# A decoder layer with sparse experts: token lists of 31 experts made inside the first expert's block, and the last sum moved to TensorE

## The chip, the cores and the metric

One core of a Trainium2 chip. The time is the device time of one execution in microseconds (us), given as the median of several runs. Times inside the kernel are counted from the start of the span of one profiled execution.

## The reference

One layer of 512 tokens of width 1024. The first half (a recurrent group of eight heads, a sparse attention group of eight heads, the output projection and a layer norm) is not touched. The second half is a mixture of experts, in which each token goes to 4 of 32:

```python
u = x * (1.0 + sc2) + sh2
logits = u @ w_router + b_router            # 512 x 32
top_val, top_idx = lax.top_k(logits, 4)
gates = softmax(top_val)
# for each chosen expert e of a token:
gu = u @ w_gu[e] + b_gu[e]                  # 1024 -> 2048, even columns gate, odd up
gate, up = minimum(gu[:, 0::2], 7), clip(gu[:, 1::2], -7, 7)
y = ((up + 1) * gate * sigmoid(1.702 * gate)) @ w_dn[e] + b_dn[e]
ffn = sum over the 4 experts of gates * y
x = layernorm(alpha * x + (1 + gt2) * ffn) * ln2_g + ln2_b
```

## The kernel before

Stages follow one another as blocks, in which each engine has its own program and its own in-order queue, and engines wait for each other on semaphores. All data is fp32; a matmul of fp32 shows as two records in the trace.

`route` (line 1174) does the output projection, the first layer norm, the scaled input u2 of the experts (stored to DRAM), the router logits, and then the bookkeeping. Expert weights are 12 MB each, and the experts are worked through in an order of rank by token count (`ORDER`, line 48). Ranks with many tokens have 128 rows or more, the others 64. Expert 0 is given the last rank by a constant (`tie`), and the order begins with that rank, so its weights are loaded during routing (lines 1233 to 1240). From the one-hot matrix of each token's four experts, TensorE makes with triangular and all-ones matrices the place of each token in its expert and the token count of each (1295 to 1301). VectorE turns counts into ranks by comparing all pairs (1394 to 1397), then into row offsets and overflow blocks (1399 to 1416), then into a row for each token and choice (1418 to 1431). 16 pairs of one-hot matrices (1432 to 1437), multiplied on TensorE (1304), turn this into the list of token ids per row, `ids`, cast at 1439. After that cast GpSimd gathers the rows of expert 0 (1311). VectorE goes on with the expert number of each rank, which SyncE reads to address the weights (1444 to 1451), and the column vectors that pick an expert's bias (1452 to 1458).

`experts` (line 1461) runs 18 big blocks (11 of 128 tokens, 7 of 64) and 17 small ones of 64 tokens, alternating. SyncE loads weights into one buffer of gate weights (8 chunks of 1 MB) and one of down weights (4 chunks), each chunk as soon as TensorE has released it (`gate_free`, `down_free`). Before the first block VectorE splits all biases into a high and a low part and makes the pick matrices (1916 to 1929), for which TensorE's first matmuls wait (`gate_big`, 1680 to 1689). A block is: gather u2 by ids (GpSimd), turn it (TensorE, 1629 or 1638), copy, bias and gate matmuls (1657 for 128 tokens, 1662 for 64, two halves of the columns side by side), clamped SwiGLU on VectorE and ScalarE, turn, down matmuls (1668, 1675). ScalarE copies y out of PSUM and stores it to DRAM (1809 to 1830). TensorE's order in one round m is gate_big(m), down_small(m-1), gate_small(m), down_big(m), with the turns put in between. VectorE's is h_small(m-1), x_small(m), hidden_big(m), hidden_small(m).

`finish` (line 1954) gathers for each of four tiles of 128 tokens the four y rows (1988), into eight buffers. VectorE adds them with the gate weights (2021, 2023), applies gate2 (2025) and the residual (2026), and takes the statistics (2027 to 2032). ScalarE normalises (2002), GpSimd applies ln2_g and ln2_b for three tiles (1992, 1994), VectorE for the last (2034, 2035). SyncE stores each tile (1979). TensorE has no work there:

```python
v.scalar_tensor_tensor(a, yk[:, n % NY, :], g, a, ALU.mult, ALU.add).then_inc(y_used, 1)   # x3 a tile
link(v.tensor_tensor(a, a, sh.modb[:, 3 * D:4 * D], ALU.mult))
link(v.scalar_tensor_tensor(a, sh.x_tm[:, i, :], ALPHA, a, ALU.mult, ALU.add))
```

## Time and profile before

| | us |
|---|---|
| median of 3 runs (1884.62 to 1885.64) | 1885.17 |
| the profiled execution's own time | 1878.43 |
| its span, first to last instruction | 1876.5 |
| TensorE busy | 1557.0 |
| VectorE busy | 648.5 |
| ScalarE busy | 280.8 |
| GpSimd busy | 165.2 |

Busy time is not time on the path: the share of an engine is an average over stages that have different limits. The mean granted TensorE clock is 0.913 of 2.4 GHz, and a stretch has either 0.50 (1.2 GHz) or 1.00. Of the span, 597 us lie before `route`, the expert stage ends at 1814, and `finish` is what is left.

### The profile page before, as it was taken

The page shows a single profiled execution, that of the slowest core. Times are in us where ns is not written, and L with a number is a line of the kernel's source. Part 1 is how long each engine was busy: PE and PEld are TensorE (multiplying, and loading weights), DVE is VectorE, ACT ScalarE, POOL GpSimd, SP SyncE. Part 2 cuts the span into 40 slices and gives each one's busy share as a digit, 9 for nine tenths or more (in the row PEclk, how much of TensorE's full clock was granted, in tenths as well). Part 3 has the DMA queues.
Part 4 walks back from the last instruction along what each step waited for, and adds up shares of the span by engine and source line. Part 5 has one row for each costly group of instructions (what it writes and reads, how often), then busy time and mean ns, then how long its engine had stood idle before and what let it go on. Part 6 is the DMA issues. An engine that isn't in the chain of part 4 may idle for free. (4 is left out here: it accounts for less than half of the span.)

```text
span 1876.5 us, 21937 instructions
## 1 busy us (share of the span) xinstructions
PE 1557.0 (83%) x8825; PEld 788.7 (42%) x8825; DVE 648.5 (35%) x1174; ACT 280.8 (15%) x514; POOL 165.2 (9%) x133
## 2 busy tenths in 40 slices
PE   2978809548874955999999999999999999999950
PEld 2756307347772443434333434444444444343310
DVE  5981796663344655111110111011011011101128
ACT  1323305523222010000000000000010010001001
POOL 1331000011113001000000000000000000000024
PEclk9989859869796966999999999999999999999985
DMA  9841960000002342998999999999999999998983
GB/s 348 298 163 42 216 179 1 6 19 3 3 3 89 138 145 89 373 403 323 357 418 418 371 357 418 427 418 388 412 388 374 406 389 370 418 386 320 424 314 129
DMA packets 99294, 504.00 MB, mean 269 GB/s; under 512 B 12616, under 2 KB 22517, under 8 KB 49845
## 3 DMA queue, kind: packets, MB, share of 16 engines
q1 hardware_dynamic: 81720, 464.01, 63.3%
q0 software_dynamic: 5808, 20.45, 3.1%
q10 hardware_dynamic: 11664, 18.12, 2.7%
q8 instruction: 71, 1.16, 0.2%
q14 instruction: 31, 0.25, 0.0%
HBM read 471.61 MB, written 30.93 MB: 268 GB/s over the span
## 5 line engine op out<-in xcount | busy, mean ns | idle before, releaser
L1657 PE MATMUL ps_big<-w_gu_raw,xT_big 128*128 128x512 f32 x704 | 310.2, 599 | 0.0
L1662 PE MATMUL ps_small<-w_gu_raw,xT_small 128*64 128x512 f32 x1088 | 242.3, 596 | 3.5 <-DMA w_gu_raw<-w_gu_dram 3.5
L1657 PEld LDWEIGHTS ps_big<-w_gu_raw,xT_big 128*128 128x128 f32 x704 | 132.6, 191 | 164.4 <-issue 162.8
L1887 DVE COPY hT_small<-ps_small 128x512 f32<-128x512 f32 x17 | 11.8, 692 | 476.4 <-PE ps_small L1652 476.4
L1668 PE MATMUL ps_y<-w_out_sb,hT_big 128*128 128x512 f32 x352 | 156.3, 597 | 0.0
L1662 PEld LDWEIGHTS ps_small<-w_gu_raw,xT_small 128*64 128x64 f32 x1088 | 74.6, 137 | 149.6 <-issue 138.4
L1675 PE MATMUL ps_y<-w_out_sb,hT_small 128*64 128x512 f32 x544 | 121.5, 596 | 3.4 <-DMA w_out_sb<-w_dn_dram 3.4
L1908 DVE TENSOR_SCALAR cat_tm<-ps_small 128x512 f32<-128x512 f32 x17 | 11.8, 692 | 318.9 <-PE ps_small L1662 318.9
L1662 PE MATMUL ps_big<-w_gu_raw,xT_big 128*64 128x512 f32 x448 | 99.2, 595 | 0.0
L1668 PEld LDWEIGHTS ps_y<-w_out_sb,hT_big 128*128 128x128 f32 x352 | 65.1, 190 | 78.0 <-issue 77.7
L1803 ACT ACTIVATE cat_tm<-cat_tm 128x1024 f32<-128x1024 f32 (+1 forms) x18 | 16.0, 890 | 454.2 <-DVE cat_tm L1895 454.2
L1675 PEld LDWEIGHTS ps_y<-w_out_sb,hT_small 128*64 128x64 f32 x544 | 37.1, 137 | 80.1 <-issue 72.1
L277 PE MATMUL project_bank<-uT_high,w_in_high 128*128 128x512 f32 (+1 forms) x144 | 58.8, 409 | 6.9 <-POOL w_in_low L338 6.9
L1065 POOL TENSOR_TENSOR LV<-ABT,consts_sb 128x256 f32<-128x256 f32 x40 | 29.2, 732 | 351.3 <-ACT ABT L1033 305.0
L338 POOL TENSOR_TENSOR w_in_low<-w_in_sb,w_in_high 128x1024 fp32r<-128x1024 f32 (+1 forms) x18 | 48.3, 2684 | 116.1 <-ACT w_in_high L301 116.1
L277 PE MATMUL project_bank<-uT_low,w_in_high 128*128 128x512 f32 (+1 forms) x144 | 57.0, 396 | 0.0
L277 PE MATMUL project_bank<-uT_high,w_in_low 128*128 128x512 f32 (+1 forms) x144 | 57.0, 396 | 0.0
L1593 POOL DMA_INDIRECT modb<-u_dram,ids x14 | 13.1, 938 | 494.0 <-PE ps_big L1629 494.0
L359 DVE SCALAR_TENSOR_TENSOR modb<-w_out_sb,c_act,modb 128x1024 f32<-128x1024 f32 x32 | 56.1, 1809 | 0.1
L1284 PE MATMUL route_bank<-w_out_sb,catT 128*128 128x512 f32 x128 | 55.5, 593 | 0.8 <-ACT catT L1317 0.8
L1662 PEld LDWEIGHTS ps_big<-w_gu_raw,xT_big 128*64 128x64 f32 x448 | 31.0, 137 | 59.0 <-issue 57.9
L1675 PE MATMUL ps_y<-w_out_sb,hT_big 128*64 128x512 f32 x224 | 51.8, 600 | 1.9 <-DMA w_out_sb<-w_dn_dram 1.7
(381 smaller groups left out, 1973.5 us busy)
## 6 DMA issues: line engine op xcount, KB each, us to landing
w_gu_raw<-w_gu_dram SPq DMA_DIRECT2D x256, 1024.0 KB, 12.8
w_out_sb<-w_dn_dram SPq DMA_DIRECT2D x128, 1024.0 KB, 13.0
w_out_sb<-w_ada_dram SPq DMA_DIRECT2D x48, 512.0 KB, 6.6
y_dram<-cat_tm SPq DMA_DIRECT2D x56, 256.0 KB, 4.9
y_dram<-modb ACTq DMA_DIRECT2D x11, 512.0 KB, 7.6
w_in_sb<-w_in_dram ACTq DMA_DIRECT2D x5, 1024.0 KB, 8.9
y_dram<-y_small ACTq DMA_DIRECT2D x34, 128.0 KB, 7.1
w_out_sb<-w_out_dram SPq DMA_DIRECT2D x1, 4096.0 KB, 16.2
```

The costliest lines, as they stand in the source:

```text
L277: last = pe.matmul(ps_p[j % 4][0:m, :], w[:, j % 2, c, 0:m], u[:, c, :], start=(c == 0 and w is wh and u is uh), stop=(c == KC - 1 and w i ...
L338: pool.tensor_tensor(wl[:, j % 2, :, 0:m], win[:, j // GT % WBUF, :, (j % GT) * P:(j % GT) * P + m], wh[:, j % 2, :, 0:m].bitcast(F32), AL ...
L359: v.scalar_tensor_tensor(a, ada[:, n % RING, :], c_act[:, k // 2:k // 2 + 1], a, ALU.mult, ALU.add).then_inc(ada_used, 1)
L1065: pool.tensor_tensor(LV[h][:, :, :], ABT[h][:, :, :], bc(sh.const(f"lev{n}"), NT), ALU.mult).then_inc(pool_step[h], 1)
L1284: last = pe.matmul(bank[2 + 2 * (i % 2) + q][:, :], catT[:, j, i * P:(i + 1) * P], sh.w_out[:, j, q * 512:(q + 1) * 512], start=(j == 0), ...
L1593: pool.indirect_dma_start(sh.modb[0:32 * t, 0:D], None, sh.u2_dram, bass.IndirectOffsetOnAxis(ap=at[0:32 * t, row // P:row // P + 1], axis ...
L1657: last = pe.matmul(ps[:, q, :], xT[:, n, :], wg[n][:, q * 512:(q + 1) * 512], start=False, stop=(n == NG - 1))
L1662: last = pe.matmul(ps[HB * (q % 2):HB * (q % 2) + HB, q // 2, :], xT[:, n, 0:HB], wg[n][:, q * 512:(q + 1) * 512], start=False, stop=(n == ...
L1668: last = pe.matmul(ps_y[:, q, :], hT[:, (2 * n + k) * P:(2 * n + k + 1) * P], wd[:, n, k, q * 512:(q + 1) * 512], start=False, stop=(n == ...
L1675: last = pe.matmul(ps_y[HB * q:HB * q + HB, 0, :], hT[:, at * HB:(at + 1) * HB], wd[:, n, k, q * 512:(q + 1) * 512], start=False, stop=(n ...
L1803: act.activation(sg_b[:, 0:256 * t], gt_b[:, 0:256 * t], ACT.Sigmoid, scale=SWIGLU_ALPHA).then_inc(sgb_ready, 1)
L1887: v.tensor_copy(hT_s[:, :], hT_s_ps).then_inc(hs_ready, 1)
```

## The change

In `route`, TensorE makes places from bf16 copies of the 0/1 matrices. From expert 0's column alone, four slot masks and four matmuls give `ids_first`, and the first gather reads that. Everything else of the bookkeeping moves to the start of VectorE's program in `experts`. Its matmuls are put into expert 0's gate pass, `gate_first`: one for the expert numbers behind chunk 0, eight list matmuls each behind chunks 2 and 3. SyncE waits for the expert numbers before it loads, GpSimd for the lists before it gathers. Expert 0's gate bias comes from a matmul of a row of ones with the raw bias row. The small block's x is turned behind the whole first gate pass. y is multiplied by gate2 as it leaves PSUM, on VectorE (`y_big`, `y_small`) instead of ScalarE's copy. `by_quarter` (VectorE, after block 0) lays row numbers and gate weights out so that one gather fetches, for 32 tokens, all four choices, each in a quarter of the partitions. In `finish`, 16 buffers take 16 gathers without waits. TensorE starts PSUM with alpha times x and adds, for each 32 tokens, a matmul with a 128x32 matrix of gate weights. VectorE takes statistics and both steps of the norm from PSUM. ScalarE keeps the square root, and GpSimd keeps the gathers. Stores are in halves of a tile.

```diff
+             ("own", p % N_EXP),
...
+             ("fold", p % 32 == np.arange(32)[None, :]),
...
+            pe.wait_ge(exact_ready, 2)
             pe.wait_ge(chosen_ready, 1)
             for i in range(NT):
                 for k in range(i):
-                    pe.matmul(bank[1][:, i * N_EXP:(i + 1) * N_EXP], sh.const("ones"), chosen[:, k, :], start=(k == 0), stop=False)
-                pe.matmul(bank[1][:, i * N_EXP:(i + 1) * N_EXP], sh.const("before"), chosen[:, i, :], start=(i == 0), stop=True)
+                    pe.matmul(bank[1][:, i * N_EXP:(i + 1) * N_EXP], ones_exact[:, :], chosen_exact[:, k, :], start=(k == 0), stop=False)
+                last = pe.matmul(bank[1][:, i * N_EXP:(i + 1) * N_EXP], before_exact[:, :], chosen_exact[:, i, :], start=(i == 0), stop=True)
+            last.then_inc(rank_done, 1)
             for k in range(NT):
-                last = pe.matmul(bank[1][:, NT * N_EXP:(NT + 1) * N_EXP], sh.const("ones"), chosen[:, k, :], start=(k == 0), stop=(k == NT - 1))
+                last = pe.matmul(bank[3][:, 0:N_EXP], ones_exact[:, :], chosen_exact[:, k, :], start=(k == 0), stop=(k == NT - 1))
             last.then_inc(rank_done, 1)
-            for n in range(NR):
-                pe.wait_ge(hot_ready, n + 1)
-                pe.matmul(bank[2][:, 0:UNITS], Qh[:, n % 4, :], Rh[:, n % 4, :], start=(n == 0), stop=(n == NR - 1)).then_inc(ids_done, 1)
+            for i in range(NT):
+                pe.wait_ge(first_hot, i + 1)
+                last = pe.matmul(bank[2][:, 0:1], Qf[:, i, :], sh.const("token")[:, i:i + 1], start=(i == 0), stop=(i == NT - 1))
+            last.then_inc(first_done, 1)
...
-            pool.wait_ge(ids_ready, 1)
             for k in range(2):
                 pool.wait_ge(u2_stored[k], 16 * NT // 2)
-            pool.indirect_dma_start(sh.modb[:, 0:D], None, sh.u2_dram, bass.IndirectOffsetOnAxis(ap=sh.ids[:, FIRST_UNIT:FIRST_UNIT + 1], axis=0)).then_inc(sh.xb_in, 16)
+            pool.wait_ge(ids_first_ready, 1)
+            pool.indirect_dma_start(sh.modb[:, 0:D], None, sh.u2_dram, bass.IndirectOffsetOnAxis(ap=sh.ids_first[:, 0:1], axis=0)).then_inc(sh.xb_in, 16)
...
-            v.tensor_tensor(chosen[:, :, :], tmp[:, 0, :, :], tmp[:, 1, :, :], ALU.add).then_inc(chosen_ready, 1)
+            v.tensor_tensor(chosen_exact[:, :, :], tmp[:, 0, :, :], tmp[:, 1, :, :], ALU.add).then_inc(chosen_ready, 1)
+            rt(v.tensor_tensor(chosen[:, :, :], tmp[:, 0, :, :], tmp[:, 1, :, :], ALU.add))
...
-            rt(v.tensor_copy(total, bank[1][:, NT * N_EXP:(NT + 1) * N_EXP]))
-            rt(v.scalar_tensor_tensor(key, total, float(N_EXP), sh.const("tie"), ALU.mult, ALU.add))
-            rt(v.tensor_tensor(beats, along(key, N_EXP, 1), along(key, N_EXP, 2), ALU.is_gt))
-            rt(v.tensor_reduce(rank, beats, AX.X, ALU.add))
...
+            rt(v.tensor_copy(pos[:, :, :], bank[1][:, 0:NT * N_EXP].rearrange("p (a b) -> p a b", b=N_EXP)))
+            for i in range(NT):
+                v.tensor_scalar(Qf[:, i, :], sh.const("slots"), pos[:, i, 0:1], chosen[:, i, 0:1], ALU.is_equal, ALU.mult).then_inc(first_hot, 1)
+            v.wait_ge(rank_done, 2)
+            v.tensor_copy(total[:, :], bank[3][:, 0:N_EXP])
+            v.wait_ge(first_done, 1)
+            v.tensor_copy(sh.ids_first[:, :], bank[2][:, 0:1]).then_inc(ids_first_ready, 1)
...
+            eng.wait_ge(expert_ready, 2)
...
+            sp.wait_ge(expert_ready, 2)
...
+            pool.wait_ge(ids_ready, 2)
             gather_small(0)
...
+            def gate_first():
+                pe.wait_ge(sh.expert_bias_in, 192)
+                for q in range(4):
+                    if q == 2:
+                        pe.wait_ge(xb_ready, 1)
+                    pe.matmul(ps_b[:, q, :], sh.const("ones")[0:1, :], sh.bias_raw[0:1, q * 512:(q + 1) * 512], start=True, stop=False)
+                for n in range(NG):
+                    pe.wait_ge(g_in[n], 16)
+                    last = gate_full(ps_b, xT_b, n)
+                    if n == NG - 1:
+                        last.then_inc(gb_done, 1)
+                    else:
+                        last.then_inc(g_used, 1)
+                    if n == 0:
+                        pe.wait_ge(picks_ready, 1)
+                        pe.matmul(ps_y[0:1, 0, 0:BLOCKS], sh.const("own")[0:N_EXP, 0:1], sh.chooses[0:N_EXP, :], start=True, stop=True).then_inc(at_done, 1)
+                    if n in (2, 3):
+                        for k in range((n - 2) * 8, (n - 1) * 8):
+                            pe.wait_ge(hot_ready, k + 1)
+                            pe.matmul(ps_y[:, 1, 0:UNITS], Qh[:, k % 8, :], Rh[:, k % 8, :], start=(k == 0), stop=(k == NR - 1)).then_inc(ids_done, 1)
...
-                gate_big(m, t, step[r], True, releases(2 * m), small_turns)
+                if m:
+                    gate_big(m, t, step[r], True, releases(2 * m), small_turns)
+                else:
+                    gate_first()
+                    small_turns()
...
-                act.wait_ge(yb_done, m + 1)
-                if m:
-                    act.wait_ge(yb_stored, stores_b[m])
-                act.copy(y_b[:, 0:256 * t], ps_y[:, 0:t // 2, :].rearrange("p q n -> p (q n)")).then_inc(yb_ready, 1)
                 act.wait_ge(yb_ready, m + 1)
...
-                act.wait_ge(ys_done, m + 1)
-                if m:
-                    act.wait_ge(ys_stored, m * 32)
-                act.copy(y_s[:, :], ps_y[:, 0, :]).then_inc(ys_ready, 1)
                 act.wait_ge(ys_ready, m + 1)
...
+            def y_big(m, t):
+                v.wait_ge(yb_done, m + 1)
+                if m:
+                    v.wait_ge(yb_stored, stores_b[m])
+                if t == 4:
+                    v.tensor_tensor(y_b, ps_y[:, :, :].rearrange("p q n -> p (q n)"), gate2, ALU.mult).then_inc(yb_ready, 1)
...
+            def by_quarter():
+                for k in range(TOP_E):
+                    for j in range(4):
+                        there, here = slice(32 * k, 32 * k + 32), slice(32 * j, 32 * j + 32)
+                        v.tensor_copy(sh.gate_q[there, :, j], sh.gate[here, :, k]).then_inc(spread, 1)
+                        v.tensor_copy(sh.rows_q[there, :, j], sh.rows[here, k, :])
+                v.wait_ge(spread, 4 * TOP_E)
+                v.tensor_tensor(sh.weigh[:, :, :], sh.const("fold").rearrange("p (a m) -> p a m", a=1).broadcast_to([P, 4 * NT, 32]),
+                                sh.gate_q[:, :, :].rearrange("p i j -> p (i j)").rearrange("p (n a) -> p n a", a=1).broadcast_to([P, 4 * NT, 32]), ALU.mult)
...
+            rt(v.scalar_tensor_tensor(key, total, float(N_EXP), sh.const("tie"), ALU.mult, ALU.add))
+            rt(v.tensor_tensor(beats, along(key, N_EXP, 1), along(key, N_EXP, 2), ALU.is_gt))
+            rt(v.tensor_reduce(rank, beats, AX.X, ALU.add))
...
+                                   ALU.is_lt, ALU.mult).then_inc(picks_ready, 1)
+            v.tensor_copy(sh.expert_at[:, BLOCKS:BLOCKS + 1], upto[0:1, N_EXP - 1:N_EXP]).then_inc(expert_ready, 1)
+            v.wait_ge(at_done, 1)
+            v.tensor_copy(sh.expert_at[:, 0:BLOCKS], ps_y[0:1, 0, 0:BLOCKS]).then_inc(expert_ready, 1)
+
+            rt(v.tensor_tensor(delta, cap, base, ALU.add))
...
+            for n in range(NR):
+                i, k = divmod(n, TOP_E)
+                if n >= 8:
+                    v.wait_ge(ids_done, n - 7)
+                v.tensor_scalar(Qh[:, n % 8, :], sh.const("slots"), spot[:, 0, k, i:i + 1], None, ALU.is_equal)
+                v.tensor_scalar(Rh[:, n % 8, :], sh.const("blocks")[:, 0:UNITS], spot[:, 1, k, i:i + 1], sh.const("token")[:, i:i + 1], ALU.is_equal, ALU.mult).then_inc(hot_ready, 1)
+            v.wait_ge(ids_done, NR)
+            v.tensor_copy(sh.ids[:, :], ps_y[:, 1, 0:UNITS]).then_inc(ids_ready, 1)
+            v.tensor_copy(sh.ids_low[:, :], ps_y[C:P, 1, 0:UNITS]).then_inc(ids_ready, 1)
...
+                    y_big(m - 1, BIG[m - 1][1])
                     h_small(m - 1)
                 if m < NS:
                     x_small(m)
                 hidden_big(m, t)
+                if m and m < NS:
+                    choose_small(m)
+                if m:
+                    y_small(m - 1)
                 if m < NS:
-                    if m:
-                        choose_small(m)
                     hidden_small(m)
                 if m + 1 < NB:
                     choose_big(m + 1, BIG[m + 1][1], BIG[m + 1][0])
+                if m == 0:
+                    v.tensor_copy(gate2_h[0:HB, :], gate2[0:HB, 0:512]).then_inc(gate2_ready, 1)
+                    v.tensor_copy(gate2_h[HB:P, :], gate2[HB:P, 512:D]).then_inc(gate2_ready, 1)
+                    by_quarter()
+                    v.wait_ge(gate2_ready, 2)
+            y_big(NB - 1, BIG[NB - 1][1])
...
+            for n in range(NY):
+                i, j = divmod(n, 4)
+                pool.indirect_dma_start(yk[:, n, :], None, sh.y_dram, bass.IndirectOffsetOnAxis(ap=sh.rows_q[:, i, j:j + 1], axis=0)).then_inc(y_in[i], 16)
+
+        @block.tensor
+        def _(pe):
+            pe.wait_ge(alpha_ready, 1)
+            for i in range(NT):
+                for q in range(2):
+                    pe.matmul(total[:, 2 * i + q, :], scaled[:, :], sh.x_tm[:, i, q * 512:(q + 1) * 512], start=True, stop=False)
+            for i in range(NT):
+                pe.wait_ge(y_in[i], 64)
+                for q in range(2):
+                    for j in range(4):
+                        last = pe.matmul(total[32 * j:32 * j + 32, 2 * i + q, :], sh.weigh[:, 4 * i + j, :], yk[:, 4 * i + j, q * 512:(q + 1) * 512],
+                                         start=False, stop=True)
+                    last.then_inc(sum_done, 1)
...
+            v.tensor_scalar(scaled[:, :], sh.const("ident"), ALPHA, None, ALU.mult).then_inc(alpha_ready, 1)
             v.wait_ge(l_in, 32)
             for i in range(NT):
-                a = acc[:, i, :]
-                for k in range(TOP_E):
-                    n = i * TOP_E + k
-                    v.wait_ge(y_in[n % NY], 16 * (n // NY + 1))
-                    g = sh.gate[:, i, k:k + 1]
-                    if k == 0:
-                        v.tensor_scalar(a, yk[:, n % NY, :], g, None, ALU.mult).then_inc(y_used, 1)
-                    else:
-                        v.scalar_tensor_tensor(a, yk[:, n % NY, :], g, a, ALU.mult, ALU.add).then_inc(y_used, 1)
-                    v.wait_ge(y_used, n + 1)
-                link(v.tensor_tensor(a, a, sh.modb[:, 3 * D:4 * D], ALU.mult))
-                link(v.scalar_tensor_tensor(a, sh.x_tm[:, i, :], ALPHA, a, ALU.mult, ALU.add))
-                v.bn_stats(st[:, i, 0:6], a[:, 0:512])
-                link(v.bn_stats(st[:, i, 6:12], a[:, 512:D]))
+                for q in range(2):
+                    v.wait_ge(sum_done, 2 * i + q + 1)
+                    v.bn_stats(st[:, i, 6 * q:6 * q + 6], total[:, 2 * i + q, :]).then_inc(stats_step, 1)
+                v.wait_ge(stats_step, 2 * i + 2)
                 v.bn_aggr(st[:, i, 12:14], st[:, i, 0:12].rearrange("p (a b) -> p a b", b=6)).then_inc(var_ready, 1)
+                v.wait_ge(var_ready, i + 1)
+                v.scalar_tensor_tensor(o[:, i, :], total[:, 2 * i:2 * i + 2, :].rearrange("p q n -> p (q n)"), st[:, i, 12:13], ln[:, 0, :],
+                                       ALU.subtract, ALU.mult).then_inc(centred, 1)
                 v.wait_ge(root_ready, i + 1)
-                link(v.reciprocal(st[:, i, 15:16], st[:, i, 14:15]))
-                v.tensor_scalar(nb[:, i:i + 1], st[:, i, 12:13], st[:, i, 15:16], -1.0, ALU.mult, ALU.mult).then_inc(shift_ready, 1)
-            v.wait_ge(normed, NT)
-            link(v.tensor_tensor(a, a, ln[:, 0, :], ALU.mult))
-            v.tensor_tensor(a, a, ln[:, 1, :], ALU.add).then_inc(last_ready, 1)
+                v.reciprocal(st[:, i, 15:16], st[:, i, 14:15]).then_inc(rstd_ready, 1)
+                v.wait_ge(rstd_ready, i + 1)
+                v.wait_ge(centred, i + 1)
+                for q in range(2):
+                    cols = slice(q * 512, (q + 1) * 512)
+                    v.scalar_tensor_tensor(o[:, i, cols], o[:, i, cols], st[:, i, 15:16], ln[:, 1, cols], ALU.mult, ALU.add).then_inc(o_ready, 1)
...
```

The routing lines between key and picks are the same instructions in their new place. The lines that moved unchanged, and those for the extra blocks that this input does not need, are left out.

## Rows read from the trace of the kernel before

**Rows 1.** Busy time by stage: length, engines busy, clock, DMA share, GB/s

```profile
668.00:760.00 92.00, 51.39 (x170) 34.60 (x170) 48.13 (x120) 5.88 (x13) 9.30 (x6) 0.62 0.44 144
...
780.00:1790.00 1010.00, 1003.03 (x3737) 401.02 (x3735) 137.98 (x199) 76.92 (x99) 28.28 (x31) 1.00 0.96 390
...
1814.00:1877.00 63.00, 0.00 (x0) 0.00 (x0) 47.91 (x46) 7.42 (x9) 33.40 (x22) 0.50 0.48 183
```

**Rows 2.** Timeline, 684 to 766 us: start, us, engine, line, operation, idle before

```profile
684.11 0.29 DVE L1386 TENSOR_TENSOR chosen<-place_tmp 128x128 f32<-128x128 f32 x1
...
690.75 0.19 DVE L1394 COPY expert_rows<-route_bank 128x32 f32<-128x32 f32 x1 [6.04 <-PE route_bank L1300]
...
696.39 0.19 DVE L1415 TENSOR_TENSOR expert_rows<-expert_rows 128x32 f32<-128x32 f32 x1
...
702.47 0.29 DVE L1436 TENSOR_SCALAR slot_hot<-consts_sb,slot_and_block 128x128 f32<-128x128 f32 x1
...
710.13 0.21 DVE L1439 CAST ids<-route_bank 128x51 int32<-128x51 f32 x1 [0.99 <-PE route_bank L1304]
...
710.63 2.08 POOL L1311 DMA_INDIRECT modb<-u_dram,ids  x1 [115.88 <-DVE ids L1439]
...
721.72 1.94 PE L1629 MATMUL ps_big<-consts_sb,modb 128*128 128x128 f32 x8 [11.63 <-PEq L1175]
...
723.76 1.01 ACT L1793 COPY xT_big<-ps_big 128x1024 f32<-128x1024 f32 x1 [40.08 <-PE ps_big L1629]
...
731.62 0.27 DVE L1875 TENSOR_SCALAR pick_small<-consts_sb,expert_chooses 128x128 fp32r<-128x128 f32 x1
...
733.75 23.01 PE L1657 MATMUL ps_big<-w_gu_raw,xT_big 128*128 128x512 f32 x48
...
739.80 40.83 SPq L1562 DMA_DIRECT2D w_gu_raw<-w_gu_dram  x16
...
763.90 1.04 PE L1707 MATMUL ps_small<-bias_halves,pick_small 128*128 128x512 f32 x2
```

**Rows 3.** Busy time in short stretches around the routing tail and the first weight matmuls

```profile
684.00:691.00 7.00, 6.18 (x28) 6.05 (x28) 0.86 (x6) 0.00 (x0) 0.00 (x0) 0.50 1.02 269
...
693.00:694.00 1.00, 0.00 (x0) 0.00 (x0) 0.97 (x5) 0.00 (x0) 0.00 (x0) 0.50 0.21 53
...
737.75:738.00 0.25, 0.25 (x1) 0.00 (x0) 0.00 (x0) 0.00 (x0) 0.00 (x0) 0.50 0.00 0
...
738.00:738.25 0.25, 0.25 (x2) 0.11 (x1) 0.00 (x0) 0.00 (x0) 0.00 (x0) 0.81 0.00 0
```

**Rows 4.** The first gather, line 1311: issue to landing

```profile
DMA to landing us min/median/max: 5.5/5.5/5.5
```

**Rows 5.** Timeline of TensorE: four 64x64, eight 128-row, eight 64-row matmuls

```profile
561.09 0.33 PE L1011 MATMUL scan_bank<-state,RR 64*64 64x64 f32 x4 [2.21 <-DVE state L1123]
...
757.33 7.13 PE L1657 MATMUL ps_big<-w_gu_raw,xT_big 128*128 128x512 f32 x16
...
1801.33 3.65 PE L1675 MATMUL ps_y<-w_out_sb,hT_big 128*64 128x512 f32 x16
```

**Rows 6.** Timeline of the last stage, GpSimd and VectorE

```profile
1814.77 0.94 POOL L1988 DMA_INDIRECT y_gathered<-y_dram,rows  x1 [93.02 <-PEq L1957]
...
1818.51 0.94 POOL L1988 DMA_INDIRECT y_gathered<-y_dram,rows  x1 [0.30 <-issue]
...
1822.46 3.92 DVE L2023 SCALAR_TENSOR_TENSOR ffn<-y_gathered,gate,ffn 128x1024 f32<-128x1024 f32 x3 [0.48 <-DMA y_gathered<-y_dram,rows]
...
1828.94 0.69 DVE L2027 BATCH_NORM_STATS2 ln_stats<-ffn 128x6 f32<-128x512 f32 x1
...
1856.99 7.84 DVE L2023 SCALAR_TENSOR_TENSOR ffn<-y_gathered,gate,ffn 128x1024 f32<-128x1024 f32 x3
...
1872.26 1.22 DVE L2035 TENSOR_TENSOR ffn<-ffn,ln_rows 128x1024 f32<-128x1024 f32 x1
```

**Rows 7.** DMA issues: gathers of the last stage, median us to landing

```profile
y_gathered<-y_dram,rows POOLq DMA_INDIRECT x16, 6.4
```

225 lines of the change are left out of this document (105 added, 120 removed).

## The prediction

> **What bounds the kernel now.** I first read the busy time by stage [rows 1]; behind the length stand the busy us of TensorE, its weight loads, VectorE, ScalarE and GpSimd, then TensorE's granted clock, the DMA engines' share and GB/s. Between 780 and 1790 us TensorE is busy 1003 of 1010 us while the DMA engines are busy 0.96 of the time: the expert stage runs at TensorE's pace, with transfers close behind, and VectorE has 872 of its 1010 us free. Nothing in that stage gets shorter by this change. What the change can win lies where TensorE does not advance the experts: the routing tail, 668 to 760 us, and the last stage, 1814 to 1876.5 us, in which TensorE does nothing at all. A microsecond taken from either end is a microsecond off the time, if the expert stage between them moves as a block.
>
> Then the timeline of the routing tail [rows 2]. VectorE has the chosen mask at 684.4, waits until 690.75 for TensorE's ranks, works through ranks, places and token lists to the cast at 710.13 (that is what the first gather waits for), then makes expert numbers and picks until the block ends. The next block begins at 721.72. VectorE then splits the biases until 731.9, and only then has TensorE its picks: the first weight matmul starts at 733.75, the first new weight load is issued at 739.80, and the first small block begins at 763.90. So the path is VectorE's from 684 to 732, and all of it but the first few us leaves that path.
>
> **Part 1, up to the first gather.** VectorE's mask still comes at 684.4. TensorE made 14 fp32 matmuls, 28 records in 6.18 us at clock 0.50 [rows 3], so 0.22 us a record and 0.44 us a matmul. Of these, the first gather now needs 10, in bf16. The trace has no bf16 matmul; its cost lies between nothing and the 4.4 us of ten fp32 ones, and I take one record for each, 2.2 us. Ranks at 686.8; copy 0.3, four slot masks at about 0.2 us each (the pace of the 32 one-hot instructions from 702.47 on [rows 2], 6.6 us), the last matmul and its latency 0.7, cast 0.2: ids_first at about 689. POOL issues the gather at 689.4. That instruction took 2.08 us [rows 2] and its rows landed 5.5 us after it was issued [rows 4], with idle DMA engines. Here they are busy with the down weights and biases until about 693 [rows 3], so I take landing at 695.5 (bounds 694.9 and 698). The block ends when POOL has issued, 691.5, and the change of block costs 0.5: 692.
>
> **Part 2, to the first weight matmul.** Turning x takes 1.9 us (721.72 to 723.66) and ScalarE's copy 1.0 [rows 2]. The bias is now four fp32 matmuls of 512 columns that need neither picks nor bias splitting. A 128-row one of 512 columns costs 0.86 us at full clock (16 records are 8 matmuls, 7.1 us [rows 5]) and 1.71 at half. TensorE begins at 695.5. In the trace it began its dense work at 731.75 and the granted clock rose from 0.50 to 1 at 738.1 [rows 3], 6.3 us later. So the clock rises at 701.8: turning to 697.4, three bias matmuls to about 702, the fourth to 703.2. Weight chunk 0 (4 matmuls) then ends at 706.6. Before, it ended at 739.3: 4.3 us of it at half clock, the rest at full. That is 32.7 us earlier, against my later loss.
>
> **Part 3, the lists inside expert 0's block.** VectorE starts at 692: from key to block counts 5.4 us (690.75 to 696.39 [rows 2] less the first copy), the picks seven small instructions at the 0.2 us of the row at 696.39, 1.4 us: ready at 699, no wait for TensorE. The expert numbers are now one small matmul after chunk 0 (0.25 us) and a copy: 707.3. SyncE reads the first number only then and issues its first load at about 708.7 (before 739.80), 31 us earlier; a register read after a wait is not priced by the trace, 0 to 2 us. VectorE, held until 707.3 by that matmul, then needs 5.6 us for the places (696.39 to 702.47 less two copies moved or gone) and 0.41 us for each of 16 one-hot pairs: the first at 713.4, the eighth 716.3, the last 720. TensorE has chunk 2 at 713.7 and must wait for the eight pairs: to 716.6, 2.9 us lost. Chunk 3 to 720.0, then the other eight list matmuls at 0.22 each, 1.9 us lost. With 0.25 for the number matmul it is 5.1 us. Bounds: 2.5 us if VectorE is early enough to leave only matmul time, 9 if TensorE's clock falls during the wait. Chunks 4 to 7 end at 735.6. The lists are ready at 722.4, POOL gathers the small block by about 730, which TensorE asks for at 735.6: hidden. The bias splitting (9.9 us) and picks run on VectorE from 722.5 to 732.9 below chunks 4 to 7: hidden, though only by 3 us. New on the path: x of the small block is turned behind chunk 7, not behind chunk 5, so the 0.7 us copy and its signal stand open, 0.9 us. The first small block starts at 737.3 instead of 763.90: **26.6 us gained**, between 21 and 30.
>
> **Part 4, the expert loop.** Scaling by gate2 moves the copies out of PSUM from ScalarE to VectorE: 1.23 + 0.69 us a pair of blocks for 17 pairs. They sit on VectorE's queue between waits. Queued behind the wait for down_big's end are the small block's h copy and hidden_big, both wanted later by TensorE. Queued behind the wait for down_small's end is hidden_small, whose input comes 13.7 us after that end anyway. TensorE asks for the big copy a whole gate pass after it can start, and for the small copy before down_big, 13 us after it can start. Cost nil; the cover is VectorE's 872 idle us. The 32 quarter copies and the gate2 halves, about 5 us once, fall below down_big of block 0. The last y copy costs 0.1 us more than on ScalarE. I put 0 here, with bounds of -5 and +6 for transfers that come out differently phased.
>
> **Part 5, the last stage.** The gathers are issued 1.25 us apart (1814.77 to 1818.51 is three [rows 6]) and land 6.4 us after issue [rows 7]. Before, the ninth waited for a free buffer and POOL then also did the scale and shift, during which three VectorE operations that take 3.92 us took 7.84 [rows 6]. Now 16 go out back to back, the last at 1833.5, landing at 1839.9; beside the first output stores I take 1840.5. The residual is eight fp32 matmuls from 1814.5, four at half clock and four at full: done by 1824.5, ahead of the first four tiles at 1824.9. Each token tile then costs eight matmuls of 32 columns of output rows. A matmul of 64 took 3.65 us for 16 records, eight matmuls: 0.43 us each, two side by side; four of 64x64 in the scan took 0.33 us together [rows 5]. I take 3.4 us a tile: it is two side by side at full clock, and four side by side at half clock. One after another it would be 6.9. The last tile is thus summed at 1843.9. VectorE then has half of the statistics 0.7 (the row at 1828.94), aggregate 0.2, centring 1.2 (a 1024-wide one at 1872.26) and two halves of the last step 1.3, with the reciprocal 0.2 and latencies 0.2: 1847.7. Before, the last VectorE instruction ended at 1873.5 [rows 6] and the span at 1876.5, so a store needs 3.0: end at 1850.7, **25.8 us gained**, between 17 and 29.
>
> The Trainium skill, TensorEngine Tiling (Array Packing), Tiling Modes, lists four independent tiles of 128x32; with it, a tile's sum would be 1.7 us at full clock, and the end some 1.7 us earlier than in my sum if the clock held. No row here shows that form. The same notes, TensorE: Matmul & The Clock Gate, Part 1, call the half clock the default that activity lifts, which speaks against the full clock in bursts that wait for gathers.
>
> **Sum.** 26.6 + 0 + 25.8 = 52.4 us. The profiled execution took 1878.43 us (span 1876.5), so it would come to 1826.0. The median of the runs is 1885.17, 6.7 above it, and I forecast that: 1832.8.
>
> **Rivals.**
> Lists that hold TensorE. VectorE's 16 pairs and the wait for the number matmul are in one queue, and chunk 3 follows both. If each of its steps costs a little more and the clock falls in the wait, 8 to 12 us are lost instead of 5: 1836 to 1840. For it: the clock is at 0.50 in the routing tail, where TensorE works in bursts between waits [rows 3]. Against: here it has been dense for some 18 us, and the gaps between list matmuls are under half a us. Chance 0.13.
> Sums one after another. 6.9 us a tile at full clock: 1824.9 + 27.6 = 1852.5, plus 6.8, is 1859.3, 8.6 later: 1841.4; at half clock 1868 to 1870. Against it are both narrower forms in [rows 5]. Chance 0.10.
> More than forecast. If the expert stage is paced by its transfers, they start 31 us earlier, not 26.6, and full-clock sums give 1.7: 1826 to 1828. For it: DMA share 0.96. Against: TensorE has no gap in which to lag. Chance 0.12.
> Slower than before. VectorE's in-order queue puts y_small behind hidden_big and ahead of hidden_small in each of 17 pairs, and TensorE waits for it before down_big. It decides from 52.4 / 17 = 3.1 us a pair; at 4 us it gives 1900. y_small can start 7 us after the gate pass and is wanted 13 us later, so that much slack would have to be gone. Chance 0.03.
> It does not do what it says. If a wait still ties the first block to the lists, the front gains nothing: 1859. In the diff only the first gather and the bias rows stand before gate_first. Chance 0.02.
> My forecast: 0.60, from 1827 to 1838.
>
> **How the numbers follow.** The measurement can tell about 0.2%, 3.8 us. The range takes in the better case and the first two rivals: 1822 to 1846. Slower by over 0.2% is the slower rival alone, 0.03; within 0.2% I put 0.02, for several losses together; faster is the rest, 0.95, since the case of an idle front edit still gains 26 us.
>
> **What would show it.** Ids_first near 689 and the first turn near 695.5; first weight matmul near 703, its first new load near 709; TensorE's gap near chunk 3 under 4 us; L1707's successor near 737; VectorE busy about 30 us more in the expert stage and TensorE still without gaps; the stage from there to its last y store as long as before; 16 gathers at 1.25 us; the last stage 37 us instead of 62.5. I am wrong if that middle piece grows, or if the last sum comes over 5 us after its gather.

## The result, and the profile after

| | before | after |
|---|---|---|
| median, us | 1885.16 (1884.62 to 1885.64) | 1840.01 (1838.61 to 1842.04) |
| ratio, with its 95% interval | | 0.9761 (0.9745 to 0.9778) |
| the profiled execution's own time | 1878.43 | 1839.47 |
| its span | 1876.5 | 1837.6 |

The change makes the kernel 45.2 us faster, where 52.4 were forecast. 1840.01 lies inside the range of 1822 to 1846, 7.2 above the number, and 2 us above the forecast's own band of 1827 to 1838. First by stage, with the columns of [rows 1]:

```profile
668.00:760.00 92.00, 70.58 (x264) 37.92 (x262) 49.85 (x130) 8.20 (x17) 5.36 (x6) 0.78 0.59 201
780.00:1790.00 1010.00, 999.90 (x3744) 397.72 (x3744) 167.02 (x231) 52.90 (x66) 27.32 (x30) 1.00 0.97 389
1801.00:1838.00 37.00, 19.30 (x80) 5.13 (x78) 17.49 (x28) 1.46 (x5) 15.01 (x16) 0.73 0.81 312
```

TensorE now works 70.6 of the 92 us of the routing tail, where it worked 51.4. In the expert stage VectorE has 29 us more to do and ScalarE 24 less, and TensorE is as full as before (1000 us where it was 1003). In the last stage TensorE has 19 us of work that it did not have.

**Where the time went.** The stretch ahead of `route` is the same code in all kernels here, but for two small entries in the table of constants, and it took from 596.4 to 610.5 us from one profiled execution to another: 597.0 in the one of before (which was 6.7 below its median) and 604.6 in the one of after. The new entries aren't the reason, as the 596.4 is of a run that has them (e11). So traces are compared by stretches between landmarks that both have: the last router logits (line 1276 before, 1273 after), the first turn of x, the first small block's bias matmul, the table load that opens `finish`, and the end.

| stretch, us | before | after | gained | forecast |
|---|---|---|---|---|
| logits to first turn | 45.58 | 19.94 | 25.6 | 26.2 |
| first turn to first small block | 42.18 | 45.68 | -3.5 | 0.4 |
| first small block to `finish` | 1050.17 | 1050.72 | -0.5 | 0 |
| `finish` to the end | 62.43 | 37.60 | 24.8 | 25.8 |
| all | | | 46.4 | 52.4 |

The front gained 22.1 of 26.6 us, and the second row holds 3.9 of the 4.5 that it missed. The timeline of the kernel after, from the mask to the small block:

```profile
692.06 0.19 PE L1296 MATMUL route_bank<-chosen,before 128*128 128x32 bf16 x1 [4.77 <-DVE chosen L1383]
...
695.15 0.16 DVE L1395 CAST ids_first<-route_bank 128x1 int32<-128x1 f32 x1 [1.09 <-PE route_bank L1303]
...
696.20 1.11 POOL L1311 DMA_INDIRECT modb<-u_dram,ids_first  x1 [93.87 <-DVEq L1182]
...
703.59 0.19 DVE L1923 SCALAR_TENSOR_TENSOR expert_rows<-rows_of_expert,consts_sb 128x32 f32<-128x32 f32 x1 [8.28 <-PEq L1182]
...
703.60 1.94 PE L1587 MATMUL ps_big<-consts_sb,modb 128*128 128x128 f32 x8 [8.48 <-PEq L1182]
...
705.47 7.19 PE L1716 MATMUL ps_big<-cat_tm,consts_sb 1*128 1x512 f32 x8
...
712.59 6.40 PE L1615 MATMUL ps_big<-w_gu_raw,xT_big 128*128 128x512 f32 x8
...
719.21 0.20 DVE L1950 CAST expert_of_block<-ps_y 1x58 int32<-1x58 f32 x1 [8.82 <-PE ps_y L1726]
...
720.47 27.80 SPq L1518 DMA_DIRECT2D w_gu_raw<-w_gu_dram  x8
...
724.88 0.29 DVE L1969 TENSOR_SCALAR hT_big<-consts_sb,slot_and_block 128x128 f32<-128x128 f32 x1
...
726.08 2.66 PE L1730 MATMUL ps_y<-sig_small,hT_big 128*128 128x51 f32 x16
...
732.08 1.88 PE L1730 MATMUL ps_y<-sig_small,hT_big 128*128 128x51 f32 x16
...
744.42 0.27 DVE L1847 TENSOR_SCALAR pick_small<-consts_sb,expert_chooses 128x128 fp32r<-128x128 f32 x1
...
747.69 0.71 PE L1596 MATMUL ps_small<-consts_sb,modb 64*128 64x64 f32 x8
...
749.28 0.70 PE L1665 MATMUL ps_small<-bias_halves,pick_small 128*128 128x512 f32 x2 [0.88 <-DVE xT_small L1853]
```

The first gather is issued at 696.20 (before, 710.63 in a `route` that began 7.6 us earlier [rows 2]), and the first turn starts at 703.60. The eight one-row bias records of line 1716, which are four matmuls, then take 7.19 us. That is twice what four matmuls of 512 columns take at full clock (3.6 us, half of the 7.13 for eight [rows 5]). The four of the first chunk of weights take 6.40, and 5.4 of these are at half clock. Short windows of the kernel after over the same stretch show why (length, then TensorE, weight loads, VectorE, ScalarE, GpSimd, clock, DMA share, GB/s):

```profile
700.00:702.00 2.00, 0.00 (x0) 0.00 (x0) 0.00 (x0) 0.00 (x0) 0.00 (x0) 0.50 0.99 259
702.00:704.00 2.00, 0.41 (x2) 0.44 (x3) 0.37 (x2) 0.00 (x0) 0.28 (x2) 0.50 0.04 16
704.00:717.75 13.75, 13.75 (x22) 5.79 (x21) 5.94 (x24) 2.29 (x2) 0.00 (x0) 0.50 0.01 2
717.75:718.00 0.25, 0.25 (x2) 0.13 (x1) 0.00 (x0) 0.00 (x0) 0.00 (x0) 0.50 0.00 0
718.00:718.25 0.25, 0.25 (x2) 0.16 (x1) 0.00 (x0) 0.00 (x0) 0.00 (x0) 0.88 0.00 0
```

The granted clock stays at 0.50 through 13.75 us in which TensorE has no gap, and rises only at 718.0, 5.4 us after chunk 0 began. The DMA engines are full until 702 and idle behind it. The first gather lands 7.0 us after its issue, among the bias transfers; e11 shows what it takes without them.

The timeline of its last stage, to be read beside [rows 6]:

```profile
1800.33 8.69 PE L2063 MATMUL ffn<-x_tm,alpha_ident 128*128 128x512 f32 x16 [4.46 <-DVE alpha_ident L2080]
...
1800.70 0.94 POOL L2056 DMA_INDIRECT y_gathered<-y_dram,rows_by_quarter  x1 [92.27 <-POOLq L1402]
...
1810.93 1.92 PE L2068 MATMUL ffn<-y_gathered,gate_weights 128*32 128x512 f32 x16 [1.91 <-DMA y_gathered<-y_dram,rows_by_quarter]
...
1815.93 2.48 PE L2068 MATMUL ffn<-y_gathered,gate_weights 128*32 128x512 f32 x16 [3.07 <-DMA y_gathered<-y_dram,rows_by_quarter]
...
1819.65 0.94 POOL L2056 DMA_INDIRECT y_gathered<-y_dram,rows_by_quarter  x1 [0.30 <-issue]
...
1821.42 3.64 PE L2068 MATMUL ffn<-y_gathered,gate_weights 128*32 128x512 f32 x16 [3.01 <-DMA y_gathered<-y_dram,rows_by_quarter]
...
1828.11 3.23 PE L2068 MATMUL ffn<-y_gathered,gate_weights 128*32 128x512 f32 x16 [3.05 <-DMA y_gathered<-y_dram,rows_by_quarter]
...
1833.79 1.41 DVE L2097 SCALAR_TENSOR_TENSOR normed<-normed,ln_stats,ln_rows 128x512 f32<-128x512 f32 x2
```

Busy time of the same kernel around its first and its third sum:

```profile
1810.00:1813.00 3.00, 1.92 (x16) 0.42 (x16) 0.77 (x2) 0.00 (x0) 2.21 (x3) 1.00 1.03 422
1818.50:1828.00 9.50, 3.64 (x16) 0.59 (x16) 7.10 (x12) 0.59 (x2) 1.79 (x2) 0.50 0.99 397
```

Sixteen gathers go out 1.25 us apart with no wait, and the wait ahead of each tile's 16 records on TensorE ends with a DMA. A tile's sum takes 1.92 us where the clock is at 1.00 and 3.64 where it is at 0.50; in the last one (3.23) the clock rose on the way. After the last sum began, 9.5 us are left.

### The profile page after: what moved, and what is told of

Read it like the earlier page. It is cut to its first block and busy times, and to the rows that moved or that the text cites. A ratio compares the mean times of both kernels' runs of the same rounds, so it can differ in the third digit from the quotient of the medians.

```text
span 1837.6 us, 22101 instructions
## 1 busy us (share of the span) xinstructions
PE 1580.4 (86%) x8905; PEld 790.2 (43%) x8905; DVE 646.5 (35%) x1228; ACT 251.1 (14%) x475; POOL 143.2 (8%) x127
## 5 line engine op out<-in xcount | busy, mean ns | idle before, releaser
L1893 DVE TENSOR_TENSOR modb<-ps_y,modb 128x1024 f32<-128x1024 f32 x11 | 13.5, 1224 | 131.4 <-PE ps_y L1626 131.4
L1782 ACT COPY hT_big<-ps_big 128x1024 f32<-128x1024 f32 (+1 forms) x18 | 15.2, 846 | 306.5 <-PE ps_big L1603 298.1
```

The source lines that it names most:

```text
L1782: act.copy(hT_b[:, 0:2 * t * P], hT_b_ps[:, 0:2 * t * P]).then_inc(hb_ready, 1)
```

## The experiments

Each ratio is against runs of the kernel before on the same chip: median 1884.85 for e1 to e4, 1877.75 (1876.58 to 1886.63) for e5, e8, e9 and e11. e6, e7 and e10 have one time each. The profile of each kernel is of one execution, so a single stretch carries that execution's spread. The stretches of each profiled execution, in us:

| kernel | logits to turn | turn to small block | to `finish` | `finish` to end | median | ratio (95%) |
|---|---|---|---|---|---|---|
| after | 19.94 | 45.68 | 1050.72 | 37.60 | 1840.01 | 0.9761 (0.9745, 0.9778) |
| e1 128-row bias | 19.82 | 40.34 | 1049.85 | 38.13 | 1833.95 | 0.9735 (0.9712, 0.9759) |
| e2 filler | 19.79 | 41.96 | 1050.39 | 38.66 | 1837.45 | 0.9755 (0.9734, 0.9776) |
| e3 front only | 19.57 | 45.64 | 1050.36 | 62.62 | 1867.77 | 0.9895 (0.9865, 0.9925) |
| e4 rear only | 45.58 | 41.65 | 1050.07 | 37.73 | 1854.24 | 0.9846 (0.9823, 0.9869) |
| e5 copies on ScalarE | 20.55 | 45.03 | 1049.99 | 38.29 | 1839.44 | 0.977 (0.9739, 0.9801) |
| e6 sums twice | 19.36 | 45.98 | 1050.63 | 39.81 | 1840.30 | |
| e7 lists later | 19.74 | 47.79 | 1051.55 | 38.30 | 1844.05 | |
| e8 e1 and e2 | 19.52 | 38.21 | 1050.43 | 38.19 | 1831.93 | 0.9733 (0.9702, 0.9765) |
| e9 e8, ln rows early | 21.56 | 38.22 | 1050.60 | 36.99 | 1832.73 | 0.9734 (0.9704, 0.9763) |
| e10 gather later | 19.62 | 45.86 | 1049.61 | 38.52 | 1839.48 | |
| e11 combined | 18.80 | 38.61 | 1050.27 | 36.87 | 1829.64 | 0.972 (0.9691, 0.9748) |

Where the code of a stretch is that of the change, the rows show how far executions differ by themselves. The stretch from the turn to the small block is so in after, e3, e5, e6 and e10 and takes 45.03 to 45.98 us. The last stage is so in after, e1, e2, e4, e5, e7, e8 and e10 and takes 37.60 to 38.66; the change's own is the shortest of them.

The edits are against the changed kernel. That kernel has no runs of its own beside theirs, so they are compared with it by stretches.

**e1, the bias matmuls with 128 rows.** Expert 0's bias comes from all 128 rows of the buffer, with a stationary matrix of which only row 0 is ones. The late rise of the clock has two readings: that it stays down while TensorE does one-row matmuls, or that it comes late behind so long an idle stretch, whatever runs first.

```diff
-  pe.matmul(ps_b[:, q, :], sh.const("ones")[0:1, :], sh.bias_raw[0:1, q * 512:(q + 1) * 512], start=True, stop=False)
+  pe.matmul(ps_b[:, q, :], sh.first_row[:, :], sh.cat[:, :, :].rearrange("p a b -> p (a b)")[:, q * 512:(q + 1) * 512], start=True, stop=False)
```

> The changed kernel, but expert 0's four gate bias matmuls take a stationary matrix of 128 rows, of which only row 0 is ones, instead of one row. Same values, same count, same 512 columns. In the changed kernel the granted clock stayed at 0.50 from the first turn (703.6) until 718.1, 5.5 us after the first weight matmul, though TensorE was busy all the time. Theory A: a matmul that uses one row of the array does not lift the clock, one with 128 rows does. Then the clock rises 5 to 7 us after these matmuls begin, near 711, and the first small block starts 3 to 5 us earlier relative to the first turn (42 us instead of 45.7): 1836. Theory B: the late rise is chance or has to do with the earlier idle time. Then the distance from first turn to first small block stays at 45.7 us within 1, and the time at 1840.

TensorE's timeline in e1, and a window over its bias matmuls:

```profile
703.58 1.94 PE L1588 MATMUL ps_big<-consts_sb,modb 128*128 128x128 f32 x8 [8.35 <-PEq L1182]
...
705.31 4.88 PE L1717 MATMUL ps_big<-cat_tm,first_row 128*128 128x512 f32 x8
...
710.03 3.60 PE L1616 MATMUL ps_big<-w_gu_raw,xT_big 128*128 128x512 f32 x8
```

```profile
708.00:710.00 2.00, 2.00 (x6) 0.83 (x5) 1.79 (x8) 0.00 (x0) 0.00 (x0) 1.00 0.02 4
```

The same turn, then 4.88 us in place of 7.19 and 3.60 in place of 6.40. The clock is at 1.00 from 708, in the middle of the bias matmuls. The stretch is 5.3 us shorter, and the one-row form takes its 7.19 us in each of the five other executions that have it without a filler (e3, e5, e6, e7, e10), with 5.75 to 6.70 for the first chunk behind it. Only the number of rows differs on TensorE, and the idle stretch ahead is the same (8.35 us, 8.48 in the change), so the second reading falls.

**e2, a filler.** Five fp32 matmuls of 512 columns on data that is at hand follow the last routing matmul, so that TensorE works while the gather is on its way. Their output is not used.

```diff
             last.then_inc(first_done, 1)
+            for n in range(FILL):
+                pe.matmul(bank[4][:, :], sh.const("ident"), sh.x_tm[:, 0, 0:512], start=True, stop=True)
```

> The changed kernel plus five fp32 matmuls of 128 rows and 512 columns on TensorE at the end of the routing stage, between the matmuls for expert 0's list and the block change; their result is not used. TensorE is idle there for 8.5 us, waiting for the gather. If the half clock is what makes expert 0's block long (theory A), the clock is full when the gather lands or soon after, the first turn takes 1.1 instead of 1.9 us, the bias matmuls 3.5 instead of 7.2, chunk 0 3.4 instead of 6.4: 5 to 7 us less, 1833 to 1835. If the half clock matters little, or if the five matmuls (8.5 us at half clock) end after the gather has landed and hold the block change, nothing is gained or 1 us is lost: 1840 to 1841.

TensorE's timeline in e2, and windows over its bias matmuls and chunk 0:

```profile
693.92 7.35 PE L1307 MATMUL route_bank<-x_tm,consts_sb 128*128 128x512 f32 x10
...
702.39 1.07 PE L1590 MATMUL ps_big<-consts_sb,modb 128*128 128x128 f32 x8 [1.12 <-PEq L1183]
...
703.39 4.23 PE L1719 MATMUL ps_big<-cat_tm,consts_sb 1*128 1x512 f32 x8
...
707.56 6.51 PE L1618 MATMUL ps_big<-w_gu_raw,xT_big 128*128 128x512 f32 x8
```

```profile
704.00:706.00 2.00, 2.00 (x6) 0.85 (x5) 1.93 (x9) 1.86 (x2) 0.00 (x0) 1.00 0.04 8
706.00:708.00 2.00, 2.00 (x4) 0.63 (x3) 1.76 (x10) 0.00 (x0) 0.00 (x0) 0.61 0.00 0
708.00:710.00 2.00, 2.00 (x3) 0.73 (x3) 1.09 (x6) 0.00 (x0) 0.00 (x0) 0.50 0.02 4
```

The filler brings the clock up: the turn takes 1.07 us in place of 1.94. Then come the one-row matmuls, from 703.39 to 707.62 and without a gap, and the clock goes from 1.00 in 704 to 706 over 0.61 in 706 to 708 to 0.50 in 708 to 710; chunk 0 takes 6.51 us. So one-row matmuls did not only fail to raise the clock, the clock fell while they ran. The stretch is 3.7 us shorter, where 5 to 7 were expected: that expectation had the bias and chunk 0 at full clock.

**e8, both.** The edits of e1 and e2 together.

> Both edits of the front together: five filler matmuls at the end of routing, and expert 0's bias matmuls over 128 rows. In the run with the filler alone the clock was full at the first turn and fell to 0.50 during the one-row bias matmuls (from 707), so that chunk 0 took 6.5 us. If one-row matmuls let the clock fall (theory A), here it stays full: turn 1.1, bias 3.5, chunk 0 3.4 us, and from the last router logits to the first small block it takes 57 to 58 us (changed kernel 65.6, either edit alone 60.2 and 61.8): 1831. If the two edits act on the same 5 us, it takes 60: 1834.

TensorE's timeline in e8:

```profile
702.17 1.07 PE L1591 MATMUL ps_big<-consts_sb,modb 128*128 128x128 f32 x8 [1.02 <-PEq L1183]
...
703.07 3.60 PE L1720 MATMUL ps_big<-cat_tm,first_row 128*128 128x512 f32 x8
...
706.51 3.60 PE L1619 MATMUL ps_big<-w_gu_raw,xT_big 128*128 128x512 f32 x8
```

Turn, bias and chunk 0 all run at full clock. The filler and the gap behind it (1.02 us, 1.12 in e2) are as in e2, so the gap isn't what let the clock fall there. The two stretches from the logits to the small block take 57.73 us where the change takes 65.62: 7.9 us less.

**e7, the lists later.** The list matmuls stand behind chunks 4 and 5, when VectorE's pairs have long been ready, so TensorE need not wait for them.

```diff
-                    if n in (2, 3):
-                        for k in range((n - 2) * 8, (n - 1) * 8):
+                    if n in (4, 5):
+                        for k in range((n - 4) * 8, (n - 3) * 8):
```

> The changed kernel with the 16 list matmuls put behind chunks 4 and 5 of expert 0's gate pass instead of 2 and 3. The first eight took 2.66 us there and the second eight 1.88. If the difference is TensorE waiting for VectorE's pairs (theory A), it goes: 0.8 us less between first turn and first small block (45.7 to 44.9). If the lists' lateness then holds the bias splitting and the picks on VectorE beyond the end of the gate pass (they ended 3 us ahead of it), the first small block comes later by 1 to 4 us. Either way the 3.6 us of the matmuls themselves stay.

Timeline of e7, the second list group and what comes ahead of the small block:

```profile
738.86 1.88 PE L1730 MATMUL ps_y<-sig_small,hT_big 128*128 128x51 f32 x16
...
751.51 0.69 DVE L1853 COPY xT_small<-ps_small 128x512 f32<-128x512 f32 x1
...
752.35 0.96 PE L1665 MATMUL ps_small<-bias_halves,pick_small 128*128 128x512 f32 x2 [4.03 <-DVE xT_small L1853]
```

Both groups now take 1.88 us, the matmuls alone. But what VectorE does behind the lists comes later too: the splitting of the biases and the picks end at 751.5 (in the change at 744.7), x of the small block is copied only then, and TensorE waits 4.03 us in front of the small block. The stretch is 2.1 us longer. This is the cover of 3 us that the prediction named, used up and overdrawn.

**e10, the gather after the change of block.** GpSimd issues the first gather as its first instruction in `experts` rather than as its last in `route`.

```diff
             pool.wait_ge(ids_first_ready, 1)
-            pool.indirect_dma_start(sh.modb[:, 0:D], None, sh.u2_dram, bass.IndirectOffsetOnAxis(ap=sh.ids_first[:, 0:1], axis=0)).then_inc(sh.xb_in, 16)
...
+            pool.indirect_dma_start(sh.modb[:, 0:D], None, sh.u2_dram, bass.IndirectOffsetOnAxis(ap=sh.ids_first[:, 0:1], axis=0)).then_inc(sh.xb_in, 16)
             pool.memset(fence[:, :], 0.0).then_inc(fence_zero, 1)
```

> The changed kernel with the first gather issued by GpSimd as its first instruction after the block change, not as its last before it. In the changed kernel the new block began at 703.56, 6.3 us after GpSimd had issued the gather and 0.4 us after the gather had landed. If the block change waits for the landing (theory A), the change is now 0.5 us and VectorE starts the ranks 7 us earlier relative to the cast of ids_first (8.3 us to about 1.5), while the first turn stays where it is, within 1 us, as it waits for the gather itself. If it waits for the bias transfers, the new block still begins when these have landed, near 702.5.

Timeline of e10 around the change of block:

```profile
696.26 0.19 DVE L1921 SCALAR_TENSOR_TENSOR expert_rows<-rows_of_expert,consts_sb 128x32 f32<-128x32 f32 x1 [0.52 <-PEq L1182]
...
696.95 1.76 POOL L1557 DMA_INDIRECT modb<-u_dram,ids_first  x1 [94.20 <-POOLq L1182]
```

VectorE starts the new block 0.5 us after the cast of the ids. In the change it started with the first turn, 8.3 us after it. So the change of block had waited for the outstanding gather to land. It had not waited for the bias transfers: in e10 the block changes at 696.3 and the DMA engines are still full until 702. The edit bought nothing: the turn needs that gather anyway (19.62 us from the logits in place of 19.94), and what VectorE got ready sooner, the number matmul, stands behind chunk 0.

**e3 and e4, each end alone.** e3 has the front of the change with the copies and the last stage of before; e4 has the last stage and the copies of the change with the routing of before. The edits swap whole functions, so only what had to be joined is shown (the first line is of e3, the others of e4):

```diff
+            rt(v.tensor_copy(sh.rows_i[:, :, :], sh.rows[:, :, :]))
...
+        sh.rows_q = e(nc.sbuf_tensor("rows_by_quarter", [P, NT, 4], I32))
+        sh.gate_q = e(nc.sbuf_tensor("gate_by_quarter", [P, NT, 4], F32))
+        sh.weigh = e(nc.sbuf_tensor("gate_weights", [P, NT * 4, 32], F32))
```

> Only the front part of the change: routing and expert 0's block as in the changed kernel, the y copies on ScalarE without gate2 and the last stage as in the kernel before. If the expert stage moves as a block and the two ends are independent, as the sum in the prediction has it, this gains what the traces give for the front, 22 us: 1863. If the expert stage is paced by its transfers, which start 19.3 us earlier in the trace (27 when the earlier stages' drift is taken out), it gains up to 27: 1858. If the front only gains because VectorE took the y copies, it gains less than 18.

> Only the rear part of the change: routing as in the kernel before; gate2 and the y copies on VectorE, the layout by quarters and the last stage as in the changed kernel. If the ends are independent it gains what the traces give for the last stage, 24.8 us: 1860, and with the run of the front part alone the two gains sum to that of the whole, 45 us. If moving the y copies to VectorE costs the expert stage time that other edits of the change hide, it gains less than 22: above 1863.

By stretches the ends are independent. The front alone takes 65.2 us from logits to small block with a last stage of 62.6 as before; the rear alone takes 37.7 us with a front of 87.2 as before. Gains of 22.6 and 24.7 us add up to 47.3, against 47.0 for both ends of the change. The medians say 17.1 and 30.6, sum 47.7, where 22 and 24.8 were expected of them. Each profiled execution carries the stretch ahead of `route`: 610.5 us in e3 and 599.2 in e4. With 11 us between them the medians cannot be split by parts as the stretches can; why that stretch differs was not tried.

**e5, copies back on ScalarE.** The multiplication by gate2 is left out, and y is copied out of PSUM by ScalarE as in the kernel before.

```diff
+                act.wait_ge(yb_done, m + 1)
+                if m:
+                    act.wait_ge(yb_stored, stores_b[m])
+                act.copy(y_b[:, 0:256 * t], ps_y[:, 0:t // 2, :].rearrange("p q n -> p (q n)")).then_inc(yb_ready, 1)
...
-                    y_big(m - 1, BIG[m - 1][1])
...
-                if m:
-                    y_small(m - 1)
```

> The changed kernel with the y copies back on ScalarE, as plain copies; the multiplication by gate2 is left out and made nowhere. If moving the copies to VectorE costs the expert stage nothing, as part 4 of the prediction has it, the stretch from the first small block's bias matmul to the last stage stays at 1050.7 us within 0.7, and the time at 1840. If the copies on VectorE hold TensorE somewhere, it shrinks by 2 us or more.

1049.99 us for the expert stage against 1050.72, and a ratio of 0.977 against 0.9761. The difference of 0.7 us over 35 blocks is no more than executions differ by: with the copies on VectorE the stage takes 1049.61 in e10, and with them on ScalarE 1050.36 in e3. No cost of the copies shows.

**e6, every sum matmul twice.** In the last stage each matmul of line 2068 is issued twice, so the sums are counted double and the output is another.

```diff
+                        for stop in (False, True):
...
-                                         start=False, stop=True)
+                                             start=False, stop=stop)
```

> The changed kernel with each of the 32 sum matmuls of the last stage made twice, so that every y row is added twice and the output is another. If four matmuls of 32 columns run side by side, as 1.9 us for 8 at full clock suggests, a tile takes 3.8 us at full and 7 at half clock; below the 5 us between gathers of a tile that is hidden for the first three tiles, and the last stage takes 39.5 to 41 us instead of 37.6. If they ran one after another, a tile would take 13.8 us and the last stage over 70.

TensorE's timeline in e6, the third and fourth tile:

```profile
1820.32 3.68 PE L2069 MATMUL ffn<-y_gathered,gate_weights 128*32 128x512 f32 x32 [2.17 <-DMA y_gathered<-y_dram,rows_by_quarter]
...
1827.22 4.98 PE L2069 MATMUL ffn<-y_gathered,gate_weights 128*32 128x512 f32 x32 [3.22 <-DMA y_gathered<-y_dram,rows_by_quarter]
```

32 records take 3.68 us, which is twice 1.84, here with the clock up; the last tile takes 4.98 in place of 3.23. The stage grew by 2.2 us against the change, and by 1.2 to 2.2 against all executions with the same last stage, which is about the growth of that last tile (1.75) alone. TensorE still waits 2.17 us for the third tile's gathers: the first three tiles' sums hide behind the gathers, also when doubled.

**e9, the norm rows earlier.** e8 with the two ln2 rows loaded at the end of the expert stage into x buffers that are free by then, so they do not run beside the first gathers.

```diff
+            sp.wait_ge(xs_turned, NS)
+            sp.wait_ge(xb_turned, n + NB)
+            sp.dma_start(sh.modb[:, 0:D], io["ln2_g"].broadcast_to([P, D])).then_inc(sh.ln2_in, 16)
+            sp.dma_start(sh.modb[:, D:2 * D], io["ln2_b"].broadcast_to([P, D])).then_inc(sh.ln2_in, 16)
```

> The run before plus: the two rows of the last layer norm (1 MB in SBUF) are loaded at the end of the expert stage, by SyncE after its last weight load, into the freed x buffers, instead of beside the first gathers of the last stage. If the last stage is paced by its transfers (share of the DMA engines 1.02 until 1825 in the changed kernel), it loses 1 MB at 420 GB/s, 2.5 us: 35.2 instead of 37.6 to 38.7, and 1828.5. If it is paced by how fast GpSimd issues gathers, 1.25 us each, nothing changes in it.

The last stage takes 36.99 us against 38.19 in e8, and the last tile's rows land 27.1 us after its start against 28.5. That is 1.2 us, half of what was expected. It is small beside the spread of that stage, but e9 and e11, which both have the edit, are the only two below 37.6. It does not show in the median (1832.73 against 1831.93). In the profiled execution of e9 the first gather landed 8.6 us after its issue (6.6 in e8), and the stretch ahead of the turn is 2.0 us longer than in e8; why was not tried.

**e11, what the runs point to.** e9, and twelve bias transfers issued by SyncE only in the new block, with expert 0's bias row loaded by itself into a buffer whose other rows are zero, and its matmuls over 64 rows.

```diff
+                sp.dma_start(sh.cat[C:C + 1, 0:2, :].rearrange("p a b -> p (a b)"), io["b_gu"][0][0:1, :]).then_inc(sh.first_bias_in, 16)
...
-                pe.wait_ge(sh.expert_bias_in, 192)
+                pe.wait_ge(sh.first_bias_in, 16)
...
+                    pe.matmul(ps_b[:, q, :], sh.const("ones")[C:P, :], sh.cat[C:P, :, :].rearrange("p a b -> p (a b)")[:, q * 512:(q + 1) * 512], start=True, stop=False)
```

> The run before plus: of the biases, routing loads only expert 0's row (put on 64 zeroed partitions, so its bias matmuls take 64 rows); the other 12 bias transfers are issued by SyncE after the block change. In the changed kernel the first gather was issued at 696.2 and landed at 703.2, behind those transfers (DMA share 1.0 until 702). If they are what it waits for, it lands 4 to 5.5 us after its issue instead of 7, and the first turn starts 1.5 to 3 us earlier: 1826.5. If the gather takes 7 us anyway, nothing is gained. If VectorE then waits for late biases behind the lists, the first small block comes later, by up to 3 us.

Timeline of e11, from the filler to chunk 0:

```profile
686.97 7.18 PE L1301 MATMUL route_bank<-x_tm,consts_sb 128*128 128x512 f32 x10
...
688.18 1.12 POOL L1310 DMA_INDIRECT modb<-u_dram,ids_first  x1 [83.51 <-DVE ids_first L1394]
...
694.45 1.07 PE L1600 MATMUL ps_big<-consts_sb,modb 128*128 128x128 f32 x8 [0.30 <-PEq L1183]
...
695.45 3.70 PE L1729 MATMUL ps_big<-cat_tm,consts_sb 64*128 64x512 f32 x8
...
699.08 3.70 PE L1628 MATMUL ps_big<-w_gu_raw,xT_big 128*128 128x512 f32 x8
```

Its first gather, from issue to landing:

```profile
DMA to landing us min/median/max: 4.3/4.3/4.3
```

The gather lands 4.3 us after its issue in place of 7.0, at 692.5, as was expected if it had waited for the bias transfers. But the filler (7.18 us from 686.97) now ends at 694.15 and the block changes behind it, so only 0.7 us of that is won against e8, where 1.5 to 3 were expected. A shorter filler wasn't tried. From the logits to the small block it takes 57.41 us and the last stage 36.87, 8.9 us less than the change in both together. Its five runs (1822.06 to 1830.87) all lie below the four of e5 on the same chip (1834.97 to 1839.86), and e5 is within a microsecond of the change by every stretch: e11 beats the changed kernel as well as the kernel before.

## Why the prediction was right, and which step failed

The direction, the two places of the gain and the still middle were right. The gain was 7.2 us short, 6.0 of it in the stretches (52.4 less 46.4), and one step carries 4.2 of these.

- **Part 1, up to the first gather: the sum held, its parts did not.** From the end of the mask to the end of the cast it took 3.4 us (691.91 to 695.31), where 4.6 were forecast: the fourteen bf16 matmuls took 0.5 us in all, where ten of them were put at 2.2. GpSimd then issued 0.9 us after the cast, not 0.4, and the rows landed 7.0 us after that in place of 6.1. The first turn came 0.6 us later than forecast, against the logits. That the sum held is luck: two parts that were put too low offset one that was put too high. The prediction let the block change 2.6 us after the issue; it changed with the landing (e10), which cost nothing there.
- **Part 2, to the first weight matmul: the step that failed.** "So the clock rises at 701.8", 6.3 us after TensorE's work begins, took the rise of [rows 3] as if any dense work would do. There the work before the rise was 2.0 us of matmuls over 64 rows (line 1686) and 4.3 us over 128. Here it was the turn, four matmuls over one row and 5.4 us of the first chunk, and the rise came 14.4 us after the first turn began. The four bias matmuls and chunk 0 cost 4.2 us more than forecast: 15.3 us from the turn to the end of chunk 0, not 11.1. Shown by e1 (128 rows: clock up in the middle of the bias), by e2 (a raised clock falls during the one-row matmuls) and by e8 (with both mended, no slow piece is left).
- **Part 3, the lists: held.** The number matmul 0.2, the first list group 2.5 and the second 1.7 us put on TensorE's path make 4.4 us, forecast 5.1; the clock stayed at 1.00 from 719 to 731. The first new load came 16.9 us after the turn, forecast 13.2, which follows from part 2. The register read after a wait, open from 0 to 2 us, was at most 1.3: that is the time from the cast's start at 719.21 to the issue at 720.47. VectorE's picks were ready at 744.7 for a small turn at 747.69: the 3 us of cover that the prediction named, and e7 showed what lies beyond it.
- **Part 4, the expert loop: held.** 1050.7 us against 1050.2, VectorE busy 29 us more; e5 finds no cost of the copies. The rival on the slower side needed 3.1 us a pair of blocks.
- **Part 5, the last stage: 24.8 of 25.8 us.** The last rows landed 28.1 us after the stage began, 1.7 later than forecast: the sixteenth gather took 8.5 us from issue to landing, where 7.0 were taken, with output stores beside it and the DMA engines full. What follows the landing took 9.5 us, not 10.2. The sum of a tile was put at 3.4 us with "two side by side at full clock, and four side by side at half clock" left open. It is the second: 1.92 us at full clock for eight matmuls is 0.24 us each, little over half of the 0.43 of the two-wide ones [rows 5]. The clock was at 0.50 for the third tile and the start of the last, which took 3.23. So the number came out because this form and a low clock met; with the clock up it would have been 1.5 us too long for each tile. The four tiles of 128x32 that the Trainium skill lists in TensorEngine Tiling (Array Packing), Tiling Modes, agree with the 1.92 us. The Trainium skill, TensorE: Matmul & The Clock Gate, Part 1, calls half clock the default that activity lifts; the 0.50 of 1818.5 to 1828, where TensorE is busy 3.64 of 9.5 us, agrees as well. The one-row matmuls of the change don't: there TensorE was busy without a gap for 13.75 us and the clock stayed at 0.50, and it is the measurement that decides.
- **The base.** The forecast added 6.7 us because the profiled execution was that much below its median. The profiled execution of after sat at its own median, and its stretch ahead of `route` took 604.6 us, where that of before took 597.0. The difference of 7.6 is about the size of the 6.7 that was added, so the step was right to make.

Of the rivals, "lists that hold TensorE" gives the right time (1836 to 1840) by the wrong mechanism: the clock did cost 4 us, but ahead of the lists and not in the wait for them. "Sums one after another" is out by the 1.92 us. "More than forecast" was half right on the four-wide sums, and the expert stage did not follow its transfers: its first load was issued 28.8 us ahead of the first small block, where it had been 24.1, and the stage took as long as ever.

## What to carry to other kernels

TensorE started its dense part here at the clock that it had been granted in the idle stretch ahead. So price the first microseconds behind a gap at the lower clock, and look at the shape of what runs there: the bias from one row cost 5.3 us more than the same matmul over 128 rows with zeros (e1). A list of small jobs on an idle engine is free only up to the moment at which its last result is asked for; moving its consumer back moves all that is queued behind. And compare traces stretch by stretch between common landmarks: here the same code ahead of the change differed by 14 us from one execution to another, nearly a third of the gain.

## What the hardware showed that was not expected

- Matmuls of one row and 512 columns kept TensorE busy without a gap, yet the granted clock stayed at 0.50 through them (705.5 to 712.6 in the change), and fell from 1.00 to 0.50 while they ran (706 to 708 in e2). Over 64 rows (e11) and 128 rows (e8) it stayed at 1.00.
- The change of block waited for an indirect gather that was still out: 8.3 us between the cast and VectorE's next instruction, 0.5 with the gather moved behind the change of block (e10).
- The same gather of 128 rows took 7.0 us from issue to landing behind queued bias transfers (6.4 to 7.7 in the other runs of that form, once 8.6, in e9), and 4.3 without them (e11).
- Matmuls of 128x32 in bf16 started 0.03 us apart at half clock; 14 of them took 0.5 us, where 14 in fp32 had taken 6.18 [rows 3].
